# Gate-bias load, third GpSimd split and whole gate units in a hybrid decoder layer

### What does this kernel compute?

```python
proj = x @ w_in                      # x: 2048 x 1024
h_a, bg_a, cg_a, q, k, v, u_c, v_c, gate_logits = jnp.split(proj, offsets, axis=-1)
y_a = short_conv_mixer(h_a, bg_a, cg_a, conv_w)
y_b = stick_breaking_attention(q, k, v)       # 4 heads x 64, strictly causal
y_c = spatial_gating_mixer(gelu(u_c), gelu(v_c), sg_w, sg_b, sg_ln_g, sg_ln_b)
gates = jax.nn.sigmoid(gate_logits.reshape(b, s, 3, 1024) + b_gate)

# stick-breaking attention, one block of queries
log_not = jnp.where(strict, -jax.nn.softplus(z), 0.0)
after = within + blk_after           # sums of log_not over the later keys
a = jnp.where(strict, jnp.exp(jax.nn.log_sigmoid(z) + after), 0.0)
y = jnp.einsum("bhqk,bkhd->bhqd", a, v)

# spatial gating, chunks of 128 tokens
f = einsum(tril(w_s), layer_norm(v)) + b_s
y_c = u * f
```

### Which lines change?

One tile for the gate biases is allocated ahead of both stages and loaded once, first, in the mixer stage; ScalarE waits there for this load alone, and the loads of the convolution go behind the small ones. GpSimd's third split of each quarter of the stage is put behind the fourth normalisation. In the attention stage a gate unit stands ahead of the first scores, and gate products are issued in whole units of 24 passes (QUARTERS = 1), so that a step has one unit, in five steps two, where it had four or five quarters. The function `slot(i)` is as before, so that a step's first unit stands before the group's first values product and a second one behind the third score product.

```diff
--- before.py
+++ after.py
@@ -401,7 +401,7 @@
 
 def gates_and_local_mixers(nc, sem, w_tiles, w_raw, w_hi, w_lo, w_loaded, w_high, w_split, b_gate, projT,
                            hT_hi, hT_lo, conv_w, sg_w, sg_b, sg_g, sg_bb,
-                           dv_nat, v_last, yT, ident, ps, qk_split):
+                           dv_nat, v_last, yT, ident, ps, qk_split, bg):
 
 
 
@@ -419,7 +419,6 @@
         sb = lambda n, s, dt=F32: ctx.enter_context(nc.sbuf_tensor(n, s, dt))
         psum = lambda n, s, dt=F32: ctx.enter_context(nc.psum_tensor(n, s, dt))
         ot = sb("gm_out", [P, TT, NT])
-        bg = sb("gm_b_gate", [P, COLS - GATES])
         conv_u = sb("gm_conv_u", [P, 2, HALO + NT])
         conv_c = sb("gm_conv_c", [P, 2, NT])
         conv_b = sb("gm_conv_b", [P, 2, NT])
@@ -442,6 +441,7 @@
         dv_ps = psum("gm_dv_ps", [P, 2 * H, DH])
         fT = psum("gm_fT", [P, 4, P])
         small_loaded = sem("gm_small_loaded")
+        bg_loaded = sem("gm_bg_loaded")
         passed = sem.keep("passed")
         product_done = sem("gm_product_done")
         evacuated = sem("gm_evacuated")
@@ -509,9 +509,8 @@
                         sp.wait_ge(yc_stored, 16 * q)
                     sp.dma_start(uT[:], rows[:, U_C:U_C + 2, q * NT:(q + 1) * NT]).then_inc(u_loaded, 16)
 
+                sp.dma_start(bg[:], b_gate).then_inc(bg_loaded, 16)
                 load_v(0)
-                load_conv(0)
-                sp.dma_start(bg[:], b_gate).then_inc(small_loaded, 16)
                 sp.dma_start(wsT[:], sg_w).then_inc(small_loaded, 16)
                 for g in range(G_C):
                     sp.dma_start(bias[64 * (g % 2):64 * (g % 2) + 64, g // 2], sg_b[g].partition_broadcast(64)
@@ -519,6 +518,7 @@
                 sp.dma_start(g_row[:], sg_g.partition_broadcast(P)).then_inc(small_loaded, 16)
                 sp.dma_start(b_row[:], sg_bb.partition_broadcast(P)).then_inc(small_loaded, 16)
                 sp.dma_start(cw[:], conv_w).then_inc(small_loaded, 16)
+                load_conv(0)
                 for t in range(TT):
                     sp.sem_inc(stored[t], 16)
                 for q in range(TT):
@@ -590,7 +590,7 @@
                 nc.gpsimd.memset(half[:], -0.5).then_inc(consts, 1)
                 nc.gpsimd.memset(conv_u[:, :, 0:HALO], 0.0).then_inc(consts, 1)
                 nc.gpsimd.memset(vT[:, :, 0:1], 0.0).then_inc(halo_done, 1)
-                pool.wait_ge(small_loaded, 9 * 16)
+                pool.wait_ge(small_loaded, 8 * 16)
 
                 nc.gpsimd.affine_select(out=wsT[:], in_=wsT[:], compare_op=ALU.is_ge, fill=0.0, base=0,
                                         pattern=[[0, G_C], [1, CHUNK]], channel_multiplier=-1
@@ -600,14 +600,15 @@
                     difference(q)
                     for k in range(CH):
                         normalise(CH * q + k)
-                        if k < PER:
+                        if k < PER - 1:
                             split(PER * q + k)
+                    split(PER * q + PER - 1)
                 pool.wait_ge(ps.stored, 16 * (N_CHUNKS + QK_CHUNKS + 1))
 
             @block.scalar
             def _(act):
                 act.sem_inc(evacuated, TT)
-                act.wait_ge(small_loaded, 9 * 16)
+                act.wait_ge(bg_loaded, 16)
                 for q in range(TT):
                     for v in range(UNITS):
                         g, t = PER * q + v // TT, v % TT
@@ -726,7 +727,7 @@
                     nc.vector.tensor_scalar(vn[:], vc, mv[:, 0:1], mv[:, 3:4], ALU.subtract, ALU.mult
                                             ).then_inc(normed, 1)
 
-                dve.wait_ge(small_loaded, 9 * 16)
+                dve.wait_ge(small_loaded, 8 * 16)
                 dve.wait_ge(consts, 2)
                 for q in range(TT):
                     for v in range(UNITS):
@@ -742,7 +743,7 @@
 
 
 def attention_and_gates(nc, sem, w_tiles, w_raw, w_hi, w_lo, w_loaded, w_high, w_split, b_gate, projT,
-                        hT_hi, hT_lo, dv_nat, v_last, qk_split, yT, ident):
+                        hT_hi, hT_lo, dv_nat, v_last, qk_split, yT, ident, bg):
 
 
 
@@ -759,8 +760,8 @@
     GB = 2
     QT = NT // P
     PARTS = S // NT
-    QUARTERS = 4
-    AHEAD = 8
+    QUARTERS = 1
+    AHEAD = 2
 
     groups = [(h, qb, kb) for h in range(H) for qb in range(PARTS) for kb in range(qb, -1, -1)]
     G = len(groups)
@@ -785,7 +786,6 @@
     with ExitStack() as ctx:
         sb = lambda n, s, dt=F32: ctx.enter_context(nc.sbuf_tensor(n, s, dt))
         ps = lambda n, s, dt=F32: ctx.enter_context(nc.psum_tensor(n, s, dt))
-        bg = sb("at_b_gate", [P, COLS - GATES])
         ot = sb("at_out", [P, GB, NT])
         q_sb = sb("at_q", [P, QS, 2, NT], F32R)
         k_sb = sb("at_k", [P, KS, NT], F32R)
@@ -800,7 +800,6 @@
         y_ps = ps("at_y_ps", [P, NT])
 
         consts = sem("at_consts")
-        bg_loaded = sem("at_bg_loaded")
         q_loaded = [sem(f"at_q_loaded{i}") for i in range(QS)]
         k_loaded = [sem(f"at_k_loaded{i}") for i in range(KS)]
         dv_loaded = [sem(f"at_dv_loaded{i}") for i in range(KS)]
@@ -865,7 +864,6 @@
                 load_q(0)
                 load_k(0)
                 load_dv(0)
-                sp.dma_start(bg[:], b_gate).then_inc(bg_loaded, 16)
                 load_q(1)
                 for x in range(1, KS):
                     load_k(x)
@@ -959,10 +957,10 @@
                     nc.scalar.activation(ot[:, u % GB], acc[:, u % GB], ACT.Sigmoid,
                                          bias=bg[:, m - GATES:m - GATES + 1]).then_inc(evacuated, 1)
 
-                act.wait_ge(bg_loaded, 16)
+                gate_unit(0)
                 survive(0)
                 survive(1)
-                for u in range(due(0) // QUARTERS):
+                for u in range(1, due(0) // QUARTERS):
                     gate_unit(u)
                 for s in range(STEPS):
                     if s >= 2 and s - 2 in last_of:
@@ -1039,6 +1037,7 @@
                                               skip_group_check=True)
                     op.then_inc(av_done, 1)
 
+                gates(QUARTERS)
                 scores(0)
                 scores(1)
                 gates(due(0))
@@ -2053,16 +2052,17 @@
             w_high, w_split = sem.keep("w_high"), sem.keep("w_split")
             weights = (w_raw, w_hi, w_lo, w_loaded, w_high, w_split)
             v_last = phase.enter_context(nc.sbuf_tensor("v_last", [P, 2, TILES], F32))
+            bg = phase.enter_context(nc.sbuf_tensor("bg", [P, COLS - GATES], F32))
             presplit = phase.enter_context(ExitStack())
             ps_raw = presplit.enter_context(nc.sbuf_tensor("ps_raw", [P, D], F32))
             ps_pair = presplit.enter_context(nc.sbuf_tensor("ps_pair", [P, 2, D], F32R))
             ps = Presplit(nc, sem, gu_w, ex_split, ps_raw, ps_pair)
             norm_and_project(nc, sem, x, ln_in_g, ln_in_b, h_dram, w_in, *weights, projT, hT_hi, hT_lo, ident, ps)
             gates_and_local_mixers(nc, sem, w_in, *weights, b_gate, projT, hT_hi, hT_lo, conv_w,
-                                   sg_w, sg_b, sg_ln_g, sg_ln_b, dv_nat, v_last, yT, ident, ps, qk_split)
+                                   sg_w, sg_b, sg_ln_g, sg_ln_b, dv_nat, v_last, yT, ident, ps, qk_split, bg)
             presplit.close()
             attention_and_gates(nc, sem, w_in, *weights, b_gate, projT, hT_hi, hT_lo, dv_nat, v_last, qk_split, yT,
-                                ident)
+                                ident, bg)
         with nc.sbuf_tensor("w_br_raw", [P, 3 * W // P, D], F32) as w_br_raw:
             w_br_loaded = sem.keep("w_br_loaded")
             with nc.sbuf_tensor("w_o_raw", [P, KT, D], F32) as w_o_raw:
```

### Where does the old version spend its time?

One profiled execution on the slowest core, in us unless ns is written; L12 is line 12 of the kernel. 1 busy time (PEld: TensorE's weight loads), 2 busy tenths in 40 slices (PEclk: granted clock), 3 DMA queues, 4 the chain that ended last, 5 costly groups with the idle time before them and its releaser, 6 DMA issues. The chain is left out here.

```text
span 2117.9 us, 25191 instructions
## 1 busy us (share of the span) xinstructions
PE 1868.4 (88%) x8520; PEld 1490.7 (70%) x8521; DVE 825.2 (39%) x1230; ACT 502.5 (24%) x754; POOL 569.9 (27%) x529
## 2 busy tenths in 40 slices
PE   3799999969999979999999958877999539999996
PEld 3588888857877768877787846655888527666773
DVE  7701101022232226666566646764333302232322
ACT  2222222222332224444444421002111001011100
POOL 5613333322222301111102000002444332434443
PEclk9999999979999989999999979988999669999998
DMA  6646666656465441323222058894334371524410
GB/s 228 204 141 222 218 220 223 208 182 204 165 209 203 172 139 62 101 60 93 73 72 78 28 192 262 252 261 147 114 119 129 149 268 64 209 72 188 168 47 30
DMA packets 137517, 327.09 MB, mean 154 GB/s; under 512 B 17889, under 2 KB 43105, under 8 KB 127585
## 3 DMA queue, kind: packets, MB, share of 16 engines
q1 hardware_dynamic: 119024, 242.12, 34.2%
q0 software_dynamic: 18416, 83.96, 11.8%
HBM read 196.92 MB, written 130.69 MB: 155 GB/s over the span
## 5 line engine op out<-in xcount | busy, mean ns | idle before, releaser
L60 DVE TENSOR_TENSOR w_lo<-w_raw,w_hi 128x1024 fp32r<-128x1024 f32 x40 | 68.0, 1699 | 454.3 <-ACT w_hi L54 454.3
L68 PE MATMUL np_acc<-hT_hi,w_hi 128*128 128x512 f32 (+1 forms) x512 | 203.3, 397 | 4.4 <-DVE hT_lo L327 3.4
L69 PE MATMUL np_acc<-hT_lo,w_hi 128*128 128x512 f32 (+1 forms) x512 | 201.6, 394 | 0.0
L70 PE MATMUL np_acc<-hT_hi,w_lo 128*128 128x512 f32 (+1 forms) x512 | 201.4, 393 | 0.0
L1087 DVE TENSOR_TENSOR_SCAN at_s<-at_s 128x512 f32<-128x512 f32 (+3 forms) x160 | 175.1, 1095 | 66.5 <-POOL at_s L899 36.6
L68 PE MATMUL gm_acc<-hT_hi,w_hi 128*128 128x512 f32 x384 | 157.5, 410 | 15.7 <-ACTq L609 15.7
L69 PE MATMUL gm_acc<-hT_lo,w_hi 128*128 128x512 f32 x384 | 153.5, 400 | 0.0
L70 PE MATMUL gm_acc<-hT_hi,w_lo 128*128 128x512 f32 x384 | 152.6, 397 | 0.0
L68 PE MATMUL at_acc<-hT_hi,w_hi 128*128 128x512 f32 x384 | 152.0, 396 | 0.0
L70 PE MATMUL at_acc<-hT_hi,w_lo 128*128 128x512 f32 x384 | 151.5, 394 | 0.0
L69 PE MATMUL at_acc<-hT_lo,w_hi 128*128 128x512 f32 x384 | 151.4, 394 | 0.0
(11 more groups left out here) (205 smaller groups left out, 3595.4 us busy)
## 6 DMA issues: line engine op xcount, KB each, us to landing
ex_split_scratch<-ps_pair POOLq DMA_DIRECT2D x32, 1024.0 KB, 5.4
gu_w<-ex_split_scratch SPq DMA_DIRECT2D x32, 1024.0 KB, 9.0
mb_gate<-projT_scratch SPq DMA_DIRECT2D x36, 768.0 KB, 8.3
w_raw<-w_in_in SPq DMA_DIRECT2D x40, 512.0 KB, 4.4
ps_raw<-gu_w_in POOLq DMA_DIRECT2D x32, 512.0 KB, 6.0
projT_scratch<-np_out SPq DMA_DIRECT2D x64, 256.0 KB, 2.4
projT_scratch<-gm_out SPq DMA_DIRECT2D x48, 256.0 KB, 2.5
projT_scratch<-at_out SPq DMA_DIRECT2D x48, 256.0 KB, 2.4
```

What stands on the lines that cost most here:

```text
L68: nc.tensor.matmul(out, w_hi[:, b, w], hT_hi[:, k, x], start=k == 0, stop=False)
L69: nc.tensor.matmul(out, w_hi[:, b, w], hT_lo[:, k, x], start=False, stop=False)
L70: last = nc.tensor.matmul(out, w_lo[:, b, w], hT_hi[:, k, x], start=False, stop=k == KT - 1)
```

### How long did it take before?

| what | value |
|---|---|
| device time, three runs | 2117.54, 2118.54, 2118.67 us |
| the profiled execution: time, span | 2119.38 us, 2117.9 us |
| TensorE busy, matmul | 1868.4 us (88% of the span) |
| VectorE, ScalarE, GpSimd busy | 825.2, 502.5, 569.9 us |
| window 452:745 (gates and mixers) | TensorE busy 276.21 of 293 us, granted clock 0.97 |
| window 800:1200 (attention) | TensorE busy 389.13, VectorE 245.94, ScalarE 177.75 of 400 us, granted clock 1.00 |
| last gate product of the mixer stage, first instruction of the attention stage (GpSimd), first score product | end 749.4, start 755.17, start 761.66 us |
| one pass of 512 columns, from start to start, at full and at half clock | 0.23 and 0.43 us |
| four transposes, from start to the next matmul | 0.35 us |
| sigmoid of 512 score columns on ScalarE (L934) | 0.60 us |

### Faster or slower?

Change in run time: +0.46%.

| kernel | median us | runs us |
|---|---|---|
| before | 2118.54 | 2117.54 to 2121.12 |
| after | 2128.52 | 2126.47 to 2130.94 |

The ratio is 1.0046 (95% interval 1.0032 to 1.0061): the change costs 10 us. The profiled execution of after took 2126.47 us, its span is 2125.0 us; that of before 2119.38 and 2117.9.

A forecast was written before the change was run, and what follows sets the result against it. The prediction took TensorE to set the pace in the attention stage, busy 389 of 400 us. Gains of 39 us against a stall of 58 gave +19 us, so 2137 us (2114 to 2153), slower by 0.9%.

The forecast's parts named there:

- Mixer stage, said 22 us: Gate and mixer stage: waits for vn (12.2 us), most half-clock stretches after them (5) and the vcT wait (4.6) go.
- Start of the attention stage, said 6 us: Attention stage's start: a gate unit of about 7 us fills the 6.5 us before the first keys, saving 6.
- Waits for the first values product, said 11.3 us: Attention stage: the 11.3 us behind b_lo go, as a whole unit lies ahead of the first values product.
- The stall, said 58 us: Behind each first values product: TensorE stalls 1.3 to 2.1 us in some 35 one-unit steps, 58 us lost.
- The strongest way to the other side: Attention steps: ScalarE and VectorE overlap more, stall only 0.7 us a step (25 us), time 2105 us; chance of faster 0.15.

### Why was the prediction right in direction and half in size?

The prediction said 2137 us (2114 to 2153), slower, by a gain of 39 us and a new stall of 58. Measured were 2128.52 us against 2118.54, a ratio of 1.0046 (1.0032 to 1.0061): slower, inside the range, with half of the forecast loss.

**The main cause, settled.** The loss comes from the gate products being issued as whole units of 24 passes ahead of each group's first values product. With quarters of a unit put back alone the kernel took 2096.36 us, 32 less, and 1.06% below the kernel before. In the kernel after, TensorE's time from the first values product of a group (512 queries by 512 keys) to the next transposes, gate passes taken off, is 153.2 us over the 40 groups; in the kernel before and in the one with quarters it is 104.9. Doubling one cast of about 0.6 us that this product releases cost 28.6 us with whole units, 19.5 of them behind these products, and nothing with quarters (2096.06 against 2096.36). So the chain behind the product ends last in the one order and has room in the other.

**Mixer stage, said 22 us: right in the sum.** The prediction had 12.2 us of waits for vn (the normalised chunk that GpSimd makes behind its split), 5 of half clock behind them and 4.6 for vcT (a copy on ScalarE, which waited for all the small loads). The stage got shorter by 22.2 us. That is the upper end: in the traces of the five other kernels that have this stage as in after, it is 18.9 to 21.9 us shorter than before. The four waits for vn are gone; the wait for vcT (4.6 us) gave way to 3.6 us for VectorE, which the prediction didn't see. What made up for it in this trace is the clock. Behind the waits for vn the passes of before were 0.43 us apart for a while; from 470 to 749.4 us its mean granted clock was 0.98 (2% of 279 us, 5.6 us lost, as said), and in after it is 1.00. The first 32 us of the stage, in which the wait for vcT lay, had a clock of 0.79, and after has 0.94 (another 4.8 us, which the prediction had not counted); all the kernels without that wait have 0.90 to 0.94 there. That is 13.2 us of waits and 10.4 of clock, with some of the low clock lying in the waits themselves. With the split alone put back the kernel took 2141.99 us, 13.5 more, with its 12.2 us of waits back, and its attention stage began 16.2 us later. So the split carries most of the gain. That the start of the stage has the rest is read from these two windows; no run changed the load order alone.

**Start of the attention stage, said 6 us: right.** The first gate unit runs from 733.1 to 741.3 us, its passes 0.43 us apart until 738.4, and the first keys are there when it ends. About 5.5 us came in.

**Waits for the first values product, said 11.3 us: right.** The nine waits for the low part of the first product's operand are gone with a whole unit ahead of it: TensorE's time from a step's first transpose to that product, gate passes taken off, fell from 91.2 to 78.4 us over the 40 groups, 12.8 less.

**The stall, said 58 us: the step that failed, by its size.** The prediction had 1.3 to 2.1 us in each of some 35 steps with one unit. The place was right and so was the release: the first values product frees a buffer, the third cast takes it. It measured 48.3 us (104.9 to 153.2), so 10 less than said; the 35 steps with one unit have 44.9 of them, 1.1 to 1.7 us each and 1.3 in the mean. Two things were wrong in it. First, the chain was taken as a plain sum up to the last scan, 4.5 us in a full step and 3.9 behind a diagonal group (one whose queries and keys are the same 512 tokens); from the first values product to the next group's transposes the trace has 4.0 to 4.4 and 3.3 to 3.5. Casts, subtractions and scans in line on an engine overlap by up to 0.1 us each. Second, the last scan isn't what TensorE waits for: in all it waited once, 0.8 us, for the scan, and 39 times, 25.9 us, for the last subtractions, each time with the fourth values product. The first of the next transposes can start on the earlier scans, while the fourth values product needs the last subtraction and has a score product behind it.

**What the prediction left out.** It spoke of one release, behind the first values product. There is one behind the second as well (the last cast). It shows when the unit is moved: laid behind the first values product and a score product instead, it covers the first release only, and the kernel took 2186.00 us; TensorE then needs 147.7 us behind the first values products and 143.0 ahead of them. In halves, one on either side, it took 2105.92 us, with 125.5 us behind them. For both I had expected that time to go back to 105. The price also isn't in the size of a unit as such: in the steps of the kernel in halves that have a third half, between the second and the third values product, that time is again what it was before (2.30 against 2.28 us in one of them). In these runs a piece of work on TensorE costs nothing beyond its own passes if it stands where the data of the next dependent product is being made, and a whole unit can stand in only one such place of a step.

**The sum.** 22.2 + 5.5 + 12.8 us gained in the parts above, 1.4 gained behind the attention stage, which the change doesn't touch, and 48.3 lost are +6.4 us, against 7.1 between the two traces; the medians are 10 us apart, and the kernel after varies by 4.5 us from run to run where the one before varies by 3.6. The strongest way to the other side, a stall of only 0.7 us a step and a faster kernel, didn't come: the stall measured 1.3 us in the mean of the steps with one unit.

### What carries over to other kernels?

Independent work on the busiest engine is worth what it covers. Count, for each dependent step, the latency from its release to its next use, and lay a piece of filler in each gap at least that long, rather than one large piece in one gap. Before a change of that order, write down what each product's end releases (a buffer counts as much as data) and how much TensorE work is left until the result is wanted; and judge a bundle by its parts, as here 22 us of gain stood beside 32 of loss.

### What did the runs show of the hardware?

The recorded wait of TensorE understates a stall of this kind. 25.9 us were shown for values products in the attention stage of the kernel after, 55.5 at their weight loads, and its distances between starts have 48.3 us more than those of the kernel before. A 512-column pass is drawn with 0.39 us while the next starts 0.23 us later, and the wait is counted from the drawn end. That hides 0.16 us in each of the 39 waits, 6 us in all. Ahead of the third values products the distances have 7.5 us more, about 0.2 each, which no view shows as a wait. And behind each of these pauses the second pass starts about 0.1 us later than behind a pass without one, 7.4 us over the third and fourth products. The four parts are 47 of the 48.3 us. The Trainium skill, TensorE: Matmul & The Clock Gate, sections "Single matmul latency" and "Back-to-back issue gap", gives for one bf16 matmul at full clock a latency of (398 + N) / 2.4 ns and for isolated matmuls a spacing of N / 2.4 + 2.5 ns, which for N = 512 come to 379 and 216 ns. The traces draw 390 ns (the profile models the ends of matmuls) and have 227 to 232 between starts, some 3 to 7% above these figures.

The clock fell without a long wait. With whole units and a cast of each group done twice no wait of the attention stage's steady part was above 1.0 us, and still the mean granted clock was 0.98 from 800 to 1200 us. Timeline of that kernel:

```profile
868.12 0.50 PE L1038 MATMUL at_y_ps<-at_b_hi,at_dv 128*128 128x512 f32 x1 [0.70 <-DVE at_b_lo L1094]
...
869.89 0.50 PE L1038 MATMUL at_y_ps<-at_b_hi,at_dv 128*128 128x512 f32 x1 [0.88 <-DVE at_b_lo L1094]
870.23 0.58 PE L1038 MATMUL at_y_ps<-at_b_lo,at_dv 128*128 128x512 f32 x1
...
871.04 2.76 PE L1025 MATMUL at_t_ps<-ident,at_s 128*128 128x128 f32 x12
```

After waits of 0.70 and 0.88 us, twelve transposes take 2.76 us, where they take 1.60 at full clock in the kernel after. With whole units alone, whose waits are as long but fewer, the clock stayed at 1.00 from 800 to 1200 us.
